# Two transformer blocks on one core: an operand of its own for the first four heads of an attention, the low parts of weights behind a head's step, and the last heads' values two steps later

## The chip, the core and the metric

The program runs on one core of a Trainium2 chip. The metric is device time in microseconds (us) of one execution, and the median of several executions counts. Before the change it is 1293.01 us (three runs, 1292.25 to 1293.03).

## The reference, cut to what matters

The program computes two blocks of a model on 256 tokens of width 1024 (16 more tokens in the first). The change is in one place of the second block, its differential attention. All arithmetic is f32.

```python
q, k, v = split(rmsnorm(h) @ b_w_qkv)        # 8 heads; q and k have two halves of 64 per head, v 128
q, k    = partial_rotary(q), partial_rotary(k)
for each head:
    p0, p1 = softmax(q0 @ k0.T), softmax(q1 @ k1.T)    # causal
    o      = (p0 - lambda * p1) @ v
    o      = rmsnorm(o, subln_g) * (1 - lambda_init)
m = concat(o) @ b_w_o                         # 1024 x 1024
h = h + rmsnorm(m, g_mix_post)
h = h + rmsnorm(sqrelu_mlp(rmsnorm(h)))       # the stage that follows
```

## The kernel before, in words

**One written order, five engines.** `two_blocks` first makes a list of items (`Order.add`), each with the marks (semaphore, value) that it has to wait for. Afterwards each engine walks the same list and issues its own part of every item, so an engine's queue has the order of the list, and an instruction that waits holds up everything behind it on its engine.

**Products.** The 256 tokens are two tiles, t = 0 and 1. Weights come in pieces of 256 rows by 512 columns. A `load` on the SP queue brings one piece into one of four raw buffers. A `split` makes of it a high part (ScalarE, L1909) and a low part, raw minus high (VectorE, L2079), in one of six slots. The raw buffer is free for the next load when the low part is made. A `product` is one piece with one tile: two chunks of 128 rows, three matmuls each, high by high, high by low and low by high (L1793 to L1795). The other operand is `x_t`, a high and a low array of eight chunks of 128 features by 272 tokens; `turn_split` fills four chunks from rows of the token tile: four transposes on TensorE (item `turn`, L1804), the high part on ScalarE (L1915), the low part on VectorE (L2083). `products` walks pieces and tiles in a given order. `release` follows the second tile's product of a piece and calls `split_next` for the piece that takes the slot. While `one_later` is set, the slot is given one piece later, so a piece's high part waits for an earlier product than the one just issued. `tick` follows each product: it runs deferred work and then one step of the running generator in `chores` (every fifth time two).

**The attention around the change.** The pieces of k, q and v for heads 0 to 3 come first (`qkv`), then those for heads 4 to 7 (`qkv_rest`, 24 products, the 860th to the 883rd counting from 0), then the output matrix (`attn_out`, 16 products, from the 884th). `qkv` (L1553) is the epilogue: ScalarE keeps the rows of the bank (`keep`, L1959), VectorE rotates q and k, TensorE and ScalarE transpose them (`lift`, L1804 and L1921). `attend_diff(g)` is the generator for the four heads of group g, on both tiles, so eight head steps numbered i. In its step i it issues, in this order,

- the values of head i - `VALUE_LAG` (`weigh`, L1883), and after the fourth head of a tile `norm_heads`;
- the transposes of head i - `TURN_LAG` (`lift` into a `diff_t` buffer, of which there are three);
- the two scores of head i (`diff_score`: TensorE L1876, VectorE adds the mask and takes the maximum L2414, ScalarE the exponential L2050);
- the join of head i - 1 (`diff_join`: VectorE L2420 and L2422, GpSimd L2513 and L2516).

`TURN_LAG` is 4 and `VALUE_LAG` 6 for both groups. A first value waits until the v rows of both tiles have been kept. `norm_heads` runs ScalarE (squares, L2057), VectorE (L2427 to L2431), GpSimd (L2508) and VectorE again (L2435, L2438), which writes the rows that `turn_heads` then transposes.

Where the turns of group 0 stand is written out by hand behind the last product of `qkv_rest`, since they write the chunks 0 to 3 of `x_t`, which those products still read:

```python
1683    while (1, 0) not in normed:
1684        chore()
1685    for t in TILES:
1686        x_t.forget(t)
1687        turn_heads(t, 0)
```

The turns of group 1 are in its generator, for tile 0 after the value of (t, j) = (1, 1) and for tile 1 two chores after the last value. The first eight products of `attn_out` (884th to 891st) read chunks 0 to 3 of both tiles, the next four chunks 4 to 7 of tile 0, the last four those of tile 1 (L1690, L1691).

Of the kernel before, what the change touches and what calls it, by code (L numbers as in the profile page):

```python
# [150 lines left out]
def plan(w):  # L151
# [50 lines left out]
    "split": ("act", "dve", "pool"), "product": ("pe",), "turn": ("pe", "act", "dve"), "lift": ("pe", "act"),  # L202
# [18 lines left out]
def two_blocks(nc, w, out):  # L221
# [12 lines left out]

    h_t = sb("h_t", [P, KC, KEYS])
# [16 lines left out]
    early = ExitStack()  # L252
    fa_raw = sb("w_fa", [P, KC, HEADS], where=early)
# [35 lines left out]
    def tick(width=COLS):  # L289
# [11 lines left out]
        for _ in range(2 if ticks[0] % 5 == 0 else 1):  # L301
            if chores:
                chore()

# [15 lines left out]

    def split_next(engine="dve"):
# [4 lines left out]
        splits.append(add("split", source=raw[:, n % RAW_SLOTS, :, 0:b.n], hi=w_hi[:, slot, :, 0:b.n],  # L326
                          lo=w_lo[:, slot, :, 0:b.n], engine=engine, mark=(f"split.{engine}", split_count[engine]),
                          freed=released[n - SPLIT_SLOTS] if n >= SPLIT_SLOTS else ()))
        if len(loads) < len(stream):
            load_next()  # L330
# [40 lines left out]
    def split_wanted(n):  # L371

        if len(splits) <= n and last_use:
            released.append(last_use.pop())
            advance()

# [68 lines left out]
    def products(blocks, x, epilogue, lead=SPLIT_SLOTS, tail=SPLIT_SLOTS, skew=0, order_of=None):  # L445
# [6 lines left out]
        def go(b, j, t):  # L452
            if t not in b.tiles:
                return
            operand, k0 = x(b)
# [868 lines left out]


# [199 lines left out]
    diff_t = Ring([rsb(f"diff_t{i}", [P, 2, P]) for i in range(3)])  # L1525
# [111 lines left out]
    def attend_diff(g):  # L1637
# [4 lines left out]
        for i in range(len(heads) + VALUE_LAG):  # L1642
            if i >= VALUE_LAG:
                while len(v_marks[g]) < 2:
                    yield
                t, hd = heads[i - VALUE_LAG]
                if t not in o_banks:
                    o_banks[t] = banks.take()
                bank, freed = o_banks[t]
                dt_, mark = turned.pop(i - VALUE_LAG)  # L1650
# [3 lines left out]
                              ready=(mark, *v_marks[g]), bank_freed=freed if j == 0 else ())  # L1654
# [3 lines left out]
                if g == 1 and (t, j) == (1, 1):  # L1658
                    turn_heads(0, 1)
# [6 lines left out]
            if i < len(heads) + VALUE_LAG - 1:  # L1666
                yield
        if g == 1:
            for _ in range(2):
                yield  # L1670
            turn_heads(1, 1)

    def turn_heads(t, g):
        item = turn_split(row[t][:, HALVES[g]], t, 4, x_t, 4 * g, normed[t, g])
        row_free[t] = (item.on("pe"),)

    TURN_LAG, VALUE_LAG = 4, 6
# [5 lines left out]
    while (1, 0) not in normed:  # L1683
        chore()
    for t in TILES:
        x_t.forget(t)
        turn_heads(t, 0)
# [11 lines left out]
    products(stages["attn_out"], lambda b: (x_t, 0), attn_out, order_of=order_of_out)  # L1699
# [373 lines left out]
    def vector_program(dve):  # L2073
        on = Steps(dve, signal["dve_step"])

        def split(it):
            if it.engine == "dve":
                on.wait_ge(signal["split.act"], it.n + 1)
                dve.tensor_tensor(it.lo, it.source, it.hi.bitcast(F32), ALU.subtract).then_inc(signal["split.dve"], 1)  # L2079

# [500 lines left out]
```

## Time and profile before

| | |
|---|---|
| median of three runs | 1293.01 us |
| the profiled execution's own time | 1287.82 us |
| its span | 1286.1 us |
| TensorE matmul busy | 1232.4 us, 96% |
| VectorE, ScalarE, GpSimd busy | 790.4, 653.2, 100.5 us |
| granted TensorE clock, mean over the span | 0.989 |
| DMA | 218.5 MB, mean 170 GB/s |

The span is the time between the first and the last instruction of the execution that the profiler took; 1.7 us lie around it. That execution was 5.2 us shorter than the median of the three others. Times in the trace count from the start of the span. A matmul's record covers its passage through the pipeline, so that neighbours overlap; how fast they follow each other is read from their starts.

### The profile page before, as it was taken

Reading aid. Unit: us, or ns where it says so; the run is one execution under the profiler, and the core shown is the slowest. Engines: PE = TensorE matmul, PEld = TensorE weight load, DVE = VectorE, ACT = ScalarE, POOL = GpSimd, SP = SyncE. Lnnn points to the kernel's source line nnn. Section 1 sums busy time; section 2 is a strip of 40 time slices with the busy share of each in tenths; the row PEclk is TensorE's granted clock in tenths of the full one; section 3 lists DMA queues with packets and bytes.
Section 4 is the critical chain, followed back from the end, with each engine's and each line's share of the span. In section 5 each row is a group of like instructions: output and inputs, shape, how many; then the busy total and the mean of one; then the engine's idle time right before and its main releaser. Section 6 shows DMA issues by size and latency. Waiting matters only on the chain.

```text
span 1286.1 us, 18705 instructions
## 1 busy us (share of the span) xinstructions
PE 1232.4 (96%) x7425; PEld 1061.1 (83%) x7425; DVE 790.4 (61%) x1237; ACT 653.2 (51%) x1025; POOL 100.5 (8%) x139
## 2 busy tenths in 40 slices
PE   7999999998999999999999999998899789999997
PEld 7999999685677899988787999887677568998876
DVE  6565654377666756644767765546867457664456
ACT  6454443554555645443664655444566436554434
POOL 3000001031000000000101000002104211000010
PEclk9999999998999999999999999999999899999999
DMA  8575555362335547555555654665563326556642
GB/s 239 182 231 178 162 185 157 108 198 84 99 110 170 186 142 255 187 169 192 193 191 165 224 184 166 213 189 152 183 205 115 104 66 229 181 173 205 190 136 99
DMA packets 112615, 218.52 MB, mean 170 GB/s; under 512 B 7314, under 2 KB 12450, under 8 KB 112400
## 3 DMA queue, kind: packets, MB, share of 16 engines
q1 hardware_dynamic: 111248, 214.62, 52.6%
q0 software_dynamic: 1280, 2.71, 1.2%
q8 instruction: 59, 0.97, 0.3%
q14 instruction: 28, 0.23, 0.1%
HBM read 216.22 MB, written 1.08 MB: 169 GB/s over the span
## 4 chain that ended last, share of the span: by engine, by line
PE 75%; DVE 10%; ACT 6%; issue 5%; DMA 2%; POOL 2%; DVEq 0%; POOLq 0%; SPq 0%; ACTq 0%
PE bank L1793 24%; PE bank L1795 24%; PE bank L1794 24%; DVE weights_lo L2079 3%; ACT weights_hi L1909 3%; PE bank L1804 2%; DVE h L2144 1%; ACT prob L1983 1%; ACT prob L2050 1%; DVE row L2104 1%; ACT squares L1928 1%; DVE prob L2294 0%; DVE prob L2414 0%; DMA h<-in_x 0%; DMA weights_raw<-in_b_w_qkv 0%
## 5 line engine op out<-in xcount | busy, mean ns | idle before, releaser
L2079 DVE TENSOR_TENSOR weights_lo<-weights_raw,weights_hi 128x1024 fp32r<-128x1024 f32 (+1 forms) x391 | 462.6, 1197 | 313.6 <-ACT weights_hi L1909 312.3
L1909 ACT ACTIVATE weights_hi<-weights_raw 128x1024 fp32r<-128x1024 f32 (+1 forms) x396 | 403.3, 1033 | 307.5 <-PE bank L1795 276.5
L1793 PE MATMUL bank<-x_t_hi,weights_hi 128*128 128x256 f32 (+1 forms) x1088 | 309.6, 285 | 1.8 <-DVE weights_lo L2079 1.8
L1795 PE MATMUL bank<-x_t_hi,weights_lo 128*128 128x256 f32 (+1 forms) x1088 | 307.4, 283 | 0.0
L1794 PE MATMUL bank<-x_t_lo,weights_hi 128*128 128x256 f32 (+1 forms) x1088 | 307.0, 282 | 0.0
L1793 PE MATMUL bank<-weights_hi,x_t_hi 128*128 128x512 f32 (+3 forms) x584 | 238.5, 408 | 12.4 <-DVE x_t_lo L2083 7.3
L1794 PE MATMUL bank<-weights_lo,x_t_hi 128*128 128x512 f32 (+3 forms) x584 | 229.3, 393 | 0.0
L1795 PE MATMUL bank<-weights_hi,x_t_lo 128*128 128x512 f32 (+3 forms) x584 | 228.7, 392 | 0.0
L1793 PEld LDWEIGHTS bank<-x_t_hi,weights_hi 128*128 128x128 f32 x1088 | 205.1, 189 | 2.6 <-DVE weights_lo L2079 2.2
L1794 PEld LDWEIGHTS bank<-x_t_lo,weights_hi 128*128 128x128 f32 x1088 | 205.5, 189 | 0.1
L1795 PEld LDWEIGHTS bank<-x_t_hi,weights_lo 128*128 128x128 f32 x1088 | 204.9, 188 | 0.0
L1793 PEld LDWEIGHTS bank<-weights_hi,x_t_hi 128*128 128x128 f32 (+1 forms) x584 | 108.8, 186 | 49.5 <-issue 12.3
L1795 PEld LDWEIGHTS bank<-weights_hi,x_t_lo 128*128 128x128 f32 (+1 forms) x584 | 108.6, 186 | 26.9
L1794 PEld LDWEIGHTS bank<-weights_lo,x_t_hi 128*128 128x128 f32 (+1 forms) x584 | 108.9, 186 | 21.2
L1793 PE MATMUL bank<-weights_hi,mlp_hid_hi 128*128 128x512 f32 x256 | 101.8, 398 | 0.0
L1794 PE MATMUL bank<-weights_lo,mlp_hid_hi 128*128 128x512 f32 x256 | 101.5, 396 | 0.0
L1795 PE MATMUL bank<-weights_hi,mlp_hid_lo 128*128 128x512 f32 x256 | 101.4, 396 | 0.0
L2496 POOL TENSOR_TENSOR stats<-stats,minus_half 128x1 f32<-128x1 f32 (+1 forms) x32 | 19.4, 606 | 584.7 <-DVE stats L2095 584.7
L1795 PEld LDWEIGHTS bank<-weights_hi,mlp_hid_lo 128*128 128x128 f32 x256 | 48.2, 188 | 11.7
L1793 PEld LDWEIGHTS bank<-weights_hi,mlp_hid_hi 128*128 128x128 f32 x256 | 48.2, 188 | 11.5
L1794 PEld LDWEIGHTS bank<-weights_lo,mlp_hid_hi 128*128 128x128 f32 x256 | 48.2, 188 | 11.5
L1795 PE MATMUL bank<-ffn_hid_hi,weights_lo 128*128 128x272 f32 x176 | 50.9, 289 | 0.0
(302 smaller groups left out, 1336.6 us busy)
## 6 DMA issues: line engine op xcount, KB each, us to landing
weights_raw<-in_ffn_w_in SPq DMA_DIRECT2D x80, 512.0 KB, 4.5
weights_raw<-in_f_w_up SPq DMA_DIRECT2D x64, 512.0 KB, 4.4
weights_raw<-in_f_w_down SPq DMA_DIRECT2D x64, 512.0 KB, 4.6
weights_raw<-in_ffn_w_out SPq DMA_DIRECT2D x44, 512.0 KB, 4.6
weights_raw<-in_w_in SPq DMA_DIRECT2D x32, 512.0 KB, 3.7
weights_raw<-in_b_w_qkv SPq DMA_DIRECT2D x24, 512.0 KB, 4.5
weights_raw<-in_a_w_in SPq DMA_DIRECT2D x16, 512.0 KB, 5.0
weights_raw<-in_ple_w_gate SPq DMA_DIRECT2D x16, 512.0 KB, 4.5
```

The lines of the kernel that those rows point to most:

```text
L1793: pe.matmul(it.to, sh, mh, start=it.first and i == 0, stop=False)
L1794: pe.matmul(it.to, sh, ml, start=False, stop=False)
L1795: last = pe.matmul(it.to, sl, mh, start=False, stop=it.last and end)
L1804: last = pe.transpose(to, rows, ident[0:n, 0:n])
L1909: act.activation(it.hi, it.source, ACT.Copy).then_inc(signal["split.act"], 1)
L1928: act.activation(it.junk, it.source, ACT.Square, accum_out=it.total).then_inc(signal["square.act"], 1)
L1983: act.activation(it.prob, it.prob, ACT.Exp, bias=it.neg, scale=-1.0, accum_out=it.total).then_inc(signal[f"{it.kind}.act"], 1)
L2050: last = act.activation(it.prob[:, c, :], it.prob[:, c, :], ACT.Exp, bias=it.neg[:, c:c + 1], scale=-1.0, accum_out=it.totals[c])
L2079: dve.tensor_tensor(it.lo, it.source, it.hi.bitcast(F32), ALU.subtract).then_inc(signal["split.dve"], 1)
L2104: dve.tensor_tensor(it.to, it.rows, it.gain, ALU.mult).then_inc(signal["rows.dve"], 1)
L2144: dve.scalar_tensor_tensor(out=it.to, in0=it.part, scalar=it.scale, in1=it.to, op0=ALU.mult, op1=ALU.add).then_inc(signal["add_normed.dve" ...
L2496: pool.tensor_tensor(it.to, it.m, it.half, ALU.pow).then_inc(signal["rsqrt.pool"], 1)
```

## The change

It does four things.

- **An operand of its own.** `h_t` (needed in the first block only) moves to the buffers that are given back early, and `heads_t`, a high and a low array of four chunks by 256 tokens, is made afterwards. `turn_heads(t, 0)` fills it, and the products of `attn_out` on chunks 0 to 3 read it. Its turns are in the generator of group 0 now, at the places that group 1's have (tile 0 behind the value of (1, 1), tile 1 two chores after the last value).
- **VectorE's part of a split later.** While `one_later` is set, the low part is a separate item `split_lo` that is added at the end of `tick`, behind the step of the generator, or where a product needs it.
- **The last heads' values later.** `VALUE_LAG` is 8 for group 1, the ring of `diff_t` has five buffers, and a value waits for the v rows of tiles up to its own only.
- The loop that ran the generator until group 0 was normed is gone.

```diff
@@ two_blocks
-    h_t = sb("h_t", [P, KC, KEYS])
...
     early = ExitStack()
+    h_t = sb("h_t", [P, KC, KEYS], where=early)
@@ tick
         for _ in range(2 if ticks[0] % 5 == 0 else 1):
             if chores:
                 chore()
+        finish_splits()
@@ split_next
+    in_two = deque()
+
+    def finish_splits():
+        while in_two:
+            item = in_two.popleft()
+            add("split_lo", hi=item.hi, lo=item.lo, source=item.source, mark=item.mark, begun=item.n + 1)
+
     def split_next(engine="dve"):
...
+        if not one_later[0]:
+            finish_splits()
-        splits.append(add("split", source=raw[:, n % RAW_SLOTS, :, 0:b.n], hi=w_hi[:, slot, :, 0:b.n],
+        splits.append(add("split", at_once=not one_later[0], source=raw[:, n % RAW_SLOTS, :, 0:b.n], hi=w_hi[:, slot, :, 0:b.n],
...
+        if one_later[0]:
+            in_two.append(splits[-1])
@@ split_wanted
+        if any(item is splits[n] for item in in_two):
+            finish_splits()
@@ go, in products
-            operand, k0 = x(b)
+            operand, k0 = x(b) if order_of is None else x(b, j)
@@ after early.close()
+    heads_t = Operand(sb("heads_t_hi", [P, 4, SEQ], F32R), sb("heads_t_lo", [P, 4, SEQ], F32R))
+    heads_fresh = (*region_marks(), ("forget_loaded", 16))
@@ attention
-    diff_t = Ring([rsb(f"diff_t{i}", [P, 2, P]) for i in range(3)])
+    diff_t = Ring([rsb(f"diff_t{i}", [P, 2, P]) for i in range(5)])
@@ attend_diff
-        for i in range(len(heads) + VALUE_LAG):
-            if i >= VALUE_LAG:
-                while len(v_marks[g]) < 2:
+        for i in range(len(heads) + VALUE_LAG[g]):
+            if i >= VALUE_LAG[g]:
+                t, hd = heads[i - VALUE_LAG[g]]
+                while len(v_marks[g]) < t + 1:
                     yield
-                t, hd = heads[i - VALUE_LAG]
...
-                              ready=(mark, *v_marks[g]), bank_freed=freed if j == 0 else ())
+                              ready=(mark, *v_marks[g][:t + 1]), bank_freed=freed if j == 0 else ())
...
-                if g == 1 and (t, j) == (1, 1):
-                    turn_heads(0, 1)
+                if (t, j) == (1, 1):
+                    turn_heads(0, g)
...
-        if g == 1:
-            for _ in range(2):
-                yield
-            turn_heads(1, 1)
+        for _ in range(2):
+            yield
+        turn_heads(1, g)

     def turn_heads(t, g):
-        item = turn_split(row[t][:, HALVES[g]], t, 4, x_t, 4 * g, normed[t, g])
+        to, c0, fresh = ((heads_t, 0, heads_fresh), (x_t, 4, ()))[g]
+        item = turn_split(row[t][:, HALVES[g]], t, 4, to, c0, normed[t, g], fresh=fresh)

-    TURN_LAG, VALUE_LAG = 4, 6
+    TURN_LAG, VALUE_LAG = 4, (6, 8)
...
     flush()
-    while (1, 0) not in normed:
-        chore()
     for t in TILES:
         x_t.forget(t)
-        turn_heads(t, 0)
...
-    products(stages["attn_out"], lambda b: (x_t, 0), attn_out, order_of=order_of_out)
+    products(stages["attn_out"], lambda b, j: (heads_t if j < half else x_t, 0), attn_out, order_of=order_of_out)
@@ vector_program
         def split(it):
-            if it.engine == "dve":
+            if it.engine == "dve" and it.at_once:
                 on.wait_ge(signal["split.act"], it.n + 1)
                 dve.tensor_tensor(it.lo, it.source, it.hi.bitcast(F32), ALU.subtract).then_inc(signal["split.dve"], 1)
+
+        def split_lo(it):
+            on.wait_ge(signal["split.act"], it.begun)
+            dve.tensor_tensor(it.lo, it.source, it.hi.bitcast(F32), ALU.subtract).then_inc(signal["split.dve"], 1)
```

## Rows read from the trace of the kernel before

**Rows 1.** Waits of TensorE over the whole span: total us, times, longest us.

```profile
PE bank L1804 <- DVE row L2438: 5.1, 2, 2.8
PE bank L1793 <- DVE weights_lo L2079: 4.8, 5, 1.8
PE bank L1883 <- ACT v_rows L1959: 3.7, 1, 3.7
```

**Rows 2.** TensorE's order of time, second group; in brackets idle us before it.

```profile
999.20 1.09 PE L1804 MATMUL bank<-identity,qk_rows 128*128 128x128 f32 x8 [0.43 <-DVE qk_rows L2407]
1001.34 0.49 PE L1876 MATMUL bank<-k_t,q_t 64*128 64x128 f32 x4 [1.05 <-ACT k_t L1921]
...
1019.32 0.77 PE L1883 MATMUL bank<-v_rows,diff_t 128*128 128x128 f32 x2 [3.74 <-ACT v_rows L1959]
...
1024.86 0.47 PE L1793 MATMUL bank<-weights_hi,x_t_hi 128*128 128x512 f32 x1 [1.81 <-DVE x_t_lo L2083]
...
1037.68 0.66 PE L1804 MATMUL bank<-identity,row 128*128 128x128 f32 x4 [2.30 <-DVE row L2438]
...
1046.44 1.09 PE L1804 MATMUL bank<-identity,row 128*128 128x128 f32 x4 [2.83 <-DVE row L2438]
```

**Rows 3.** Busy time, granted clock (PEclk), DMA share and GB/s by stretch.

```profile
963.60:999.20 35.60, 34.31 (x180) 26.19 (x179) 25.12 (x79) 24.27 (x60) 13.25 (x18) 1.00 0.42 130
999.20:1006.00 6.80, 5.75 (x25) 4.11 (x26) 2.28 (x10) 2.30 (x8) 0.00 (x0) 0.75 0.49 160
...
1019.30:1024.80 5.50, 3.74 (x15) 2.54 (x15) 2.46 (x9) 2.33 (x7) 1.65 (x2) 0.70 0.32 98
1024.80:1030.40 5.60, 5.54 (x19) 3.91 (x20) 1.64 (x7) 1.14 (x4) 0.34 (x1) 0.70 0.00 0
...
1037.70:1043.60 5.90, 5.90 (x32) 4.79 (x32) 3.69 (x5) 2.42 (x4) 0.00 (x0) 1.00 0.40 132
1043.60:1049.90 6.30, 3.48 (x12) 2.89 (x12) 3.05 (x6) 1.54 (x2) 1.01 (x1) 0.73 0.11 43
```

**Rows 4.** VectorE's order of time, first group of heads.

```profile
976.92 1.37 DVE L2079 TENSOR_TENSOR weights_lo<-weights_raw,weights_hi 128x1024 fp32r<-128x1024 f32 x1 [1.61 <-ACT weights_hi L1909]
...
983.07 1.45 DVE L2079 TENSOR_TENSOR weights_lo<-weights_raw,weights_hi 128x1024 fp32r<-128x1024 f32 x1 [1.32 <-ACT weights_hi L1909]
...
987.82 0.69 DVE L2438 TENSOR_TENSOR row<-row,subln_g 128x512 f32<-128x512 f32 x1
...
992.37 0.69 DVE L2438 TENSOR_TENSOR row<-row,subln_g 128x512 f32<-128x512 f32 x1
```

**Rows 5.** ScalarE's order of time, both groups of heads.

```profile
979.00 0.51 ACT L2050 ACTIVATE prob<-prob,stats 128x256 f32<-128x256 f32 x1 [1.96 <-DVE stats L2414]
...
983.50 0.59 ACT L2057 ACTIVATE temp<-bank 128x512 f32<-128x512 f32 x1
...
1018.50 0.67 ACT L1959 ACTIVATE v_rows<-bank,stats 128x512 f32<-128x512 f32 x1
```

**Rows 6.** TensorE's order of time, first group of heads and what follows.

```profile
977.10 0.70 PE L1876 MATMUL bank<-k_t,q_t 64*128 64x256 f32 x4 [0.85 <-ACT diff_t L1921]
...
981.05 0.38 PE L1883 MATMUL bank<-v_rows,diff_t 128*128 128x128 f32 x2
...
985.05 0.61 PE L1883 MATMUL bank<-v_rows,diff_t 128*128 128x128 f32 x4
...
987.10 1.05 PE L1883 MATMUL bank<-v_rows,diff_t 128*128 128x128 f32 x8
...
989.39 0.39 PE L1793 MATMUL bank<-weights_hi,x_t_hi 128*128 128x512 f32 x1
...
994.95 0.39 PE L1793 MATMUL bank<-weights_hi,x_t_hi 128*128 128x512 f32 x1
```

**Rows 7.** GpSimd's order of time, joins of the first group.

```profile
982.26 0.74 POOL L2516 TENSOR_TENSOR diff<-prob 128x256 f32<-128x256 f32 x1
...
983.98 1.14 POOL L2516 TENSOR_TENSOR diff<-prob 128x256 f32<-128x256 f32 x1
```

More of the change, by code:

```diff
@@ L201 @@
     "load": (), "gain": (), "fetch": (), "store": (), "region": (),
-    "split": ("act", "dve", "pool"), "product": ("pe",), "turn": ("pe", "act", "dve"), "lift": ("pe", "act"),
+    "split_lo": (), "split": ("act", "dve", "pool"), "product": ("pe",), "turn": ("pe", "act", "dve"), "lift": ("pe", "act"),
     "square": ("act",), "rsqrt": ("dve", "pool"), "first_mean": ("dve",), "rows": ("dve",), "gained": ("dve",),
@@ L1649, in attend_diff @@
                 bank, freed = o_banks[t]
-                dt_, mark = turned.pop(i - VALUE_LAG)
+                dt_, mark = turned.pop(i - VALUE_LAG[g])
                 j = hd - 4 * g
@@ L1665, in attend_diff @@
                 joined[i - 1] = join(*scored.pop(i - 1), heads[i - 1][0])
-            if i < len(heads) + VALUE_LAG - 1:
+            if i < len(heads) + VALUE_LAG[g] - 1:
                 yield
-        if g == 1:
-            for _ in range(2):
-                yield
-            turn_heads(1, 1)
+        for _ in range(2):
+            yield
+        turn_heads(1, g)
     def turn_heads(t, g):
-        item = turn_split(row[t][:, HALVES[g]], t, 4, x_t, 4 * g, normed[t, g])
+        to, c0, fresh = ((heads_t, 0, heads_fresh), (x_t, 4, ()))[g]
+        item = turn_split(row[t][:, HALVES[g]], t, 4, to, c0, normed[t, g], fresh=fresh)
         row_free[t] = (item.on("pe"),)
-    TURN_LAG, VALUE_LAG = 4, 6
+    TURN_LAG, VALUE_LAG = 4, (6, 8)
     normed = {}
@@ L2438, in norm_heads @@
             dve.tensor_tensor(it.to, it.to, it.gain, ALU.mult).then_inc(signal["norm_heads.dve"], 1)
-        work = {"split": split, "turn": turn, "rsqrt": rsqrt, "first_mean": first_mean, "rows": rows, "turn_columns": turn_columns,
+        work = {"split": split, "split_lo": split_lo, "turn": turn, "rsqrt": rsqrt, "first_mean": first_mean, "rows": rows, "turn_columns": turn_columns,
                 "columns_split": columns_split, "diagonals": diagonals, "gate_silu": gate_silu, "residual": residual,
```

## The prediction, made before the changed kernel ran

> **What bounds the kernel now.** I read the waits of TensorE first, over the whole span. Most are of one kind, the next operand's rows at a stage's end, and the change touches few of them: the rows of normed heads (5.1 us) and the v rows (3.7 us) lie in the attention [rows 1]. The low parts of weights hold TensorE for 4.8 us in all, none of it there. So I went through TensorE's order of time in the attention. Its six idle stretches from 998 us on, in the second group of heads, are the argument [rows 2]: 0.43 and 1.05 us before the first scores, 3.74 for the v rows of tile 1, 1.81 for the low part of the first heads' operand, 2.30 and 2.83 for the two turns of the second group. Third, the table of stretches with the granted clock [rows 3]. From 963.6 to 999.2 TensorE is busy 34.31 of 35.60 us at full clock; then the mean clock falls four times, to 0.75, 0.70, 0.70 and 0.73. There are two levels, 2.4 and 1.2 GHz, so one minus the mean, times the length, is what a fall costs at most: 1.70 us (6.8 x 0.25), 1.65, 1.68 and 1.70. The falls stand at or soon after idle stretches, yet none is seen in 1037.7 to 1043.6, right behind 2.30 us of idleness: I can't derive them, only price them.
>
> The reader is to see that these waits are chains, not busy engines. VectorE's low part waits 1.61 us for ScalarE's high part [rows 4], the scores behind it on VectorE are long there, and ScalarE in turn sits 1.96 us until VectorE has done them [rows 5]. Each queue's head waits for the other's.
>
> **The change, part by part.**
>
> *(a) Low parts behind the head's step.* VectorE now does the scores before it waits for ScalarE. No instruction is added: 1.37 us (as long as in [rows 4]) moves behind some 1 us of score and ratio work. Going through the three queues by hand from 970 us, ScalarE's exponentials start 1.8 to 2 us earlier, the 1.96 us of [rows 5]. TensorE's 0.85 us wait for a transposed head [rows 6] goes, since ScalarE's queue, behind which that copy stood, is ahead by then (the longer ring helps too): 0.85 us gained, bounds 0 and 0.85. At 997 us the rotation of tile 1 no longer stands behind a low part, so the 0.43 us goes. The 1.05 us is mostly ScalarE's four copies of q and k, which stay; I take 0.3 off. Together 0.73, bounds 0 and 1.48.
>
> What is queued behind the new item: the low part is now behind `norm_heads`, in which VectorE waits for ScalarE and GpSimd. The piece split at 983.07 [rows 4] comes about 2.3 us later than now. TensorE first reads it in the 876th product, at 994.95 [rows 6], 10.4 us after it is done now. The raw buffer frees as much later, the SP queue's load with it, and DMA is at 0.42 of its time in that stretch [rows 3]; the next piece for that buffer is wanted four pieces, eight products, later. Hidden; uncovered it would cost 2.3 us for each piece.
>
> *(b) The first turns moved into group 0.* Removed is the place behind the 883rd product, where TensorE idles 1.81 us [rows 2] until high and low part are made; the 884th product will find its operand made 20 us before. Certain: 1.81. The eight transposes themselves move and cost the same. But two waits are added, in a stretch that has none. From the end of the last value of a tile to its turn a chain of five steps on four engines runs. Its length, undisturbed, is that of the second group's tile 1: one product and 2.83 us of idleness lie between [rows 2]; a product is (994.95 - 989.39)/4 = 1.39 us [rows 6]; so 4.2 us.
>
> - Tile 0: from the value at 981.05 (ends 981.3) to behind the value of (1, 1), which starts at 985.05 [rows 6] and whose last two matmuls follow within 0.4 us, TensorE has 4.1 us of work. ScalarE's squares start now at 983.50 [rows 5], 2.2 us after the value, and the rows are done at 988.51 (987.82 + 0.69) [rows 4]. As the change leaves it, ScalarE is ahead by nearly 2 us and TensorE by 0.85, so the squares come about 1 us after the value: 4.2 + 0.9 - 4.1 = 1.0 us of waiting. Bounds: 0, and 3.0 if the rows come as late as now (988.5 - 985.5).
> - Tile 1: the turn comes two products after the last value, 4.2 - 2.8 = 1.4 us of waiting. Bounds 0 and 2.1: now the rows are done at 993.06 [rows 4], 4.9 us after the value's end at 988.15 [rows 6], with a low part of 1.2 us in the chain.
>
> Behind the waiting turn on TensorE stand the next transposes and products, and ScalarE's and VectorE's parts of the turn hold their queues as long; they have been ahead, so I charge nothing further. Added: 2.4 us. On ScalarE the extra wait for `h_t`'s old users is over since the first block: 0.
>
> *(c) Values of the second group later.* Between the 883rd product and the first value there will be a pair of scores and the 884th product. The v rows of tile 0 are enough, and ScalarE's copy for tile 1, at 1018.50 now [rows 5] because it stands behind exponentials that stand behind a low part, is wanted four values later. The 3.74 us goes; it would be 2.1 if TensorE covered only a product and its share. I take 3.74. The ring of five holds the heads in flight. Each later value meets heads that have been joined: GpSimd takes 1.7 us for a head (from one addition to the next, 983.98 - 982.26) [rows 7], a step of TensorE with product (1.39), scores (0.70) [rows 6] and a transpose some 2.2.
>
> *(d) Turns of the second group.* Tile 0's keeps its distance from the last value, two products and two values, about 3.9 us with a transpose. Its chain now has joins on GpSimd and a low part in it; both are gone or earlier, so it is 4.2 plus 0.2 on ScalarE: 0.5 us stays of 2.30. Gained 1.8, bounds 0 and 2.3. Tile 1's turn stays one product behind its value: 2.83 us stay.
>
> *(e) Clock.* Two of the four falls stand at the waits of 3.74 and 1.81 us. With these gone I take both away: 1.65 + 1.68 = 3.3, bounds 0 and 3.3. The fall after 999 and that at the last turn stay in the sum. For the two new waits I assume none, since the 0.85 us wait in the first group and the 2.30 us one show none.
>
> *A shared interface.* At 982.26 GpSimd's addition for a head takes 0.74 us, at 983.98, while the 1.45 us low part runs on VectorE, 1.14 us [rows 7]; such a low part beside GpSimd is 0.23 us over the 1.22 us of most. The Trainium skill, page "GPSIMD Engine Reference", section "8. Key points", says that GpSimd shares its SBUF interfaces with VectorE and that they contend where a VectorE instruction has two SBUF inputs; a low part has, and the trace agrees. That rule speaks against this change: the low part now follows the ratio, just when GpSimd begins the join. By the rows it is 0.4 us for each of the last four heads of a group, 1.6 us if nothing covers it; the sum takes 0, since GpSimd is idle for longer than that between heads.
>
> **Sum.** Gone: 0.85 + 0.73 + 3.74 + 1.81 + 1.8 = 8.9 us of waits and 3.3 of clock, 12.2. Added: 2.4. Net 9.8 us, from the profiled execution's 1287.82 to 1278.0. That execution lies 5.2 below the median of 1293.01; I move the difference over unchanged: **1283.2 us**. All lower bounds together (0 + 0 + 2.1 + 1.8 + 0 - 3.0 - 2.1, no clock) give a loss of 1.2 us; all upper ones, with the fall after 999 gone and the new waits at 0, 15 us gained. A measurement of this kernel can tell about 0.2%, 2.6 us, from no change.
>
> **The rivals.**
>
> - *Late first turn.* The rows of the first heads come as late as now (1.0 becomes 3.0), and the clock falls once behind the new waits, 1.7 us: net 6.1, 1286.9. For it: two falls stand behind idleness of 1.05 and 1.81 us. Against: ScalarE's 1.96 us must go for the scores to move at all. 0.16.
> - *Nothing hidden in group 0 waits.* Both new waits are below 0.5 us altogether and the fall after 999 goes too: 9.8 + 2.0 + 1.0 and some, 1280.5. 0.11.
> - *The shared interface decides*, 1.6 us: 1284.8. For it the 1.14 us row, against it GpSimd's idleness. 0.07.
> - *ScalarE's queue takes the place of the v rows' wait.* A head's step with its product is two exponentials of 0.51 us [rows 5] with the reading of a sum each, a copy and half a high part, which I estimate at 2.3 us, against TensorE's 2.2; if its backlog reappears at the transposed heads, the 3.74 and one fall come back: net 4.4, 1288.6. 0.06. With the late first turn on top net 0.7, 1292.3: no change, 0.06.
> - *Slower: low parts too late.* Place: VectorE's queue behind `norm_heads` and the head's step, sixteen deferred pieces. If TensorE waited for each, at the low part's length of 1.22 us, that is 19.5 us against 9.8 gained: 1302.7. It decides from 0.6 us per piece, which needs the 10.4 us of slack to be used up by the delay or by loads that start late. For it: 4.8 us of such waits elsewhere [rows 1]. Against: 2.3 us of delay. 0.04.
>
> **How the numbers follow.** The forecast has 0.50, the rivals 0.16, 0.11, 0.07, 0.06, 0.06 and 0.04. The range 1280.0 to 1288.0 takes in the forecast, the first three rivals and their bounds, 0.84, and leaves out 0.16. Faster by over 0.2% (below 1290.4): all but the last two, 0.90; within: 0.06; slower: 0.04.
>
> **What would show it.** In the changed profile, the scores on VectorE should stand before the low part, and ScalarE's waits for them be under 1 us; the v rows' wait of 3.74 us and the 1.81 us before the 884th product should be gone; two waits of TensorE for rows, of 1.0 and 1.4 us, should stand near 985 and 991 us, where it had none, and of the second group's one of 0.5 and one of 2.8. The stretch from 963.6 us to the 892nd product (1049.9 now) should be 10 us shorter, and what follows alike. I am wrong if a wait for low weight parts appears there, if the first turns wait over 3 us, or if the clock falls as often as before.

## The result, and the profile after

The changed kernel takes 1278.84 us (median of 4 runs, 1276.52 to 1283.74) against 1293.02 (median of 4, 1292.25 to 1294.84): a ratio of 0.9893, 95% interval 0.9859 to 0.9927. It is faster by 14.2 us, 1.1%, and 1.2 us below the low end of the range. Four executions that differ by 7 us don't fix their median to 1.2 us: the interval of the ratio, times 1293.02, is 1274.8 to 1283.6 us. The profiled execution is the shortest of these four, 1276.52 us with a span of 1274.8, against the 1287.82 of before: 11.3 us less.

The stretch to compare runs from the start of the 860th product to the start of the 900th. It holds all that the change touches; I call it **the attention** below. It took 100.47 us before (962.27 to 1062.74) and takes 88.68 now. What follows the 900th product lasts 223.3 or 223.4 us in every profile of this study, before and after. What lies ahead of the attention is 0.45 us longer now. So all of the gain is in the attention, 11.8 us.

The table of stretches of the kernel after; columns are the stretch, its length, busy time of TensorE, of its weight loads, of VectorE, ScalarE and GpSimd with their counts, the granted clock, the DMA share and GB/s.

```profile
962.72:1051.40 88.68, 80.66 (x417) 61.30 (x416) 58.12 (x162) 53.34 (x131) 31.58 (x37) 1.00 0.36 111
963.60:999.20 35.60, 32.85 (x172) 24.69 (x172) 23.88 (x72) 23.69 (x59) 14.67 (x18) 1.00 0.40 121
999.20:1006.00 6.80, 5.65 (x35) 4.68 (x34) 3.80 (x14) 3.82 (x9) 0.00 (x0) 1.00 0.43 141
...
1015.60:1025.00 9.40, 9.36 (x49) 6.83 (x47) 6.27 (x17) 7.07 (x21) 8.67 (x8) 1.00 0.38 114
1025.00:1035.00 10.00, 9.41 (x52) 7.97 (x52) 5.84 (x10) 4.58 (x7) 1.57 (x2) 1.00 0.41 122
1035.00:1045.00 10.00, 7.18 (x34) 5.76 (x33) 4.43 (x8) 2.40 (x7) 1.01 (x1) 1.00 0.26 89
```

It answers to [rows 3]: the clock is 1.00 in every line, where four stretches had 0.70 to 0.75. And TensorE's order of time in the kernel after; in brackets the idle time ahead of the instruction and what ended it.

```profile
986.46 0.66 PE L1819 MATMUL bank<-identity,row 128*128 128x128 f32 x4 [1.18 <-DVE row L2457]
...
993.86 0.66 PE L1819 MATMUL bank<-identity,row 128*128 128x128 f32 x4 [1.44 <-DVE row L2457]
...
1004.37 0.49 PE L1891 MATMUL bank<-k_t,q_t 64*128 64x128 f32 x4 [1.15 <-ACT k_t L1936]
...
1025.59 0.44 PE L1819 MATMUL bank<-identity,diff 128*128 128x128 f32 x2 [0.62 <-POOL diff L2535]
...
1029.56 0.60 PE L1819 MATMUL bank<-identity,row 128*128 128x128 f32 x4
...
1038.08 0.66 PE L1819 MATMUL bank<-identity,row 128*128 128x128 f32 x4 [2.82 <-DVE row L2457]
...
1051.40 0.47 PE L1808 MATMUL bank<-weights_hi,x_t_hi 128*128 128x512 f32 x1 [0.67 <-DVE x_t_lo L2102]
```

These and 0.67 us at the end are all its waits over 0.2 us in the attention, 7.88 us; before they were 13.70, the six of [rows 2], the 0.85 of [rows 6] and the one of 0.69 at the end. The reader is to see four things. The v rows' 3.74 us and the 0.43 ahead of the last rotated rows are gone, and so is the 1.81 ahead of the 884th product. Two waits for heads' rows stand where none was, 1.18 and 1.44 us. The turn of the second group's tile 0 (1029.56) has no bracket: 2.30 became nothing. And a wait that I had not foreseen has come in, 0.62 us for GpSimd's join.

Why the queues moved is seen on VectorE and ScalarE, in the first group of heads. VectorE:

```profile
976.32 0.42 DVE L2433 CUSTOM_DVE_ANT_0 prob<-bank,causal_neg_between_zeros 128x256 f32<-128x256 f32 x1 [1.40 <-PE bank L1891]
...
978.76 1.72 DVE L2098 TENSOR_TENSOR weights_lo<-weights_raw,weights_hi 128x1024 fp32r<-128x1024 f32 x1
...
985.72 0.69 DVE L2457 TENSOR_TENSOR row<-row,subln_g 128x512 f32<-128x512 f32 x1
...
993.11 0.69 DVE L2457 TENSOR_TENSOR row<-row,subln_g 128x512 f32<-128x512 f32 x1
```

ScalarE:

```profile
974.57 0.51 ACT L2065 ACTIVATE prob<-prob,stats 128x256 f32<-128x256 f32 x1 [1.07 <-DVE stats L2433]
...
977.13 0.51 ACT L2065 ACTIVATE prob<-prob,stats 128x256 f32<-128x256 f32 x1 [0.36 <-DVE stats L2433]
```

Two heads' scores (977.68 the second) go by before the low part at 978.76, which waits for nothing. In [rows 4] a low part stood ahead of the scores and had itself waited 1.61 us. The exponential that waited 1.96 us in [rows 5] now waits 1.07, the next one 0.36. The rows for the first turn are ready at 986.41 (985.72 + 0.69), 2.1 us sooner than in [rows 4]. And GpSimd, two lines of the first group and three of the second; the low part of 978.76 runs beside the line at 979.38, another (from 1022.44, 1.50 us) beside the one at 1022.84:

```profile
979.38 1.89 POOL L2532 TENSOR_SCALAR prob<-prob,stats 128x256 f32<-128x256 f32 x1
...
982.07 0.93 POOL L2532 TENSOR_SCALAR prob<-prob,stats 128x256 f32<-128x256 f32 x1
...
1020.29 1.75 POOL L2532 TENSOR_SCALAR prob<-prob,stats 128x256 f32<-128x256 f32 x1 [0.38 <-DVE stats L2441]
...
1022.84 1.90 POOL L2532 TENSOR_SCALAR prob<-prob,stats 128x256 f32<-128x256 f32 x1
1024.81 0.72 POOL L2535 TENSOR_TENSOR diff<-prob 128x256 f32<-128x256 f32 x1
```

The multiplication of a head takes 0.93 us alone and 1.75 to 1.90 beside a low part. The join of the one at 1022.84 ends at 1025.53 (1024.81 + 0.72); it is the one that TensorE waits for at 1025.59.

### The profile page after: what moved, and what is told of

Its sections match the earlier page's. It is cut to its first block, busy times and chain, and to the rows that moved or that the text cites. A ratio compares the mean times of both kernels' runs of the same rounds, so it can differ in the third digit from the quotient of the medians.

```text
span 1274.8 us, 18705 instructions
## 1 busy us (share of the span) xinstructions
PE 1226.6 (96%) x7425; PEld 1057.5 (83%) x7425; DVE 790.8 (62%) x1237; ACT 653.7 (51%) x1025; POOL 105.6 (8%) x139
## 4 chain that ended last, share of the span: by engine, by line
PE 79%; DVE 9%; ACT 5%; issue 4%; POOL 2%; DMA 1%; DVEq 0%; POOLq 0%; SPq 0%; ACTq 0%
PE bank L1808 25%; PE bank L1810 25%; PE bank L1809 25%; PE bank L1819 2%; DVE weights_lo L2094 2%; ACT weights_hi L1924 2%; DVE h L2163 1%; ACT prob L1998 1%; DVE row L2123 1%; PE bank L1891 1%; ACT squares L1943 1%; DVE prob L2313 0%; DMA h<-in_x 0%; DMA weights_raw<-in_ple_w_proj 0%; DMA weights_raw<-in_a_w_in 0%
## 5 line engine op out<-in xcount | busy, mean ns | idle before, releaser
L2094 DVE TENSOR_TENSOR weights_lo<-weights_raw,weights_hi 128x1024 fp32r<-128x1024 f32 (+1 forms) x376 | 443.8, 1195 | 301.3 <-ACT weights_hi L1924 299.9
L1808 PE MATMUL bank<-weights_hi,x_t_hi 128*128 128x512 f32 (+2 forms) x568 | 230.4, 406 | 10.6 <-DVE x_t_lo L2102 5.5
L1809 PE MATMUL bank<-weights_lo,x_t_hi 128*128 128x512 f32 (+2 forms) x568 | 221.8, 390 | 0.0
L1810 PE MATMUL bank<-weights_hi,x_t_lo 128*128 128x512 f32 (+2 forms) x568 | 221.2, 389 | 0.0
L1808 PEld LDWEIGHTS bank<-weights_hi,x_t_hi 128*128 128x128 f32 (+1 forms) x568 | 104.9, 185 | 45.7 <-issue 10.8
L1810 PEld LDWEIGHTS bank<-weights_hi,x_t_lo 128*128 128x128 f32 (+1 forms) x568 | 104.9, 185 | 26.0
L1809 PEld LDWEIGHTS bank<-weights_lo,x_t_hi 128*128 128x128 f32 (+1 forms) x568 | 105.1, 185 | 20.7
```

What stands on the lines that cost most here:

```text
L1808: pe.matmul(it.to, sh, mh, start=it.first and i == 0, stop=False)
L1809: pe.matmul(it.to, sh, ml, start=False, stop=False)
L1810: last = pe.matmul(it.to, sl, mh, start=False, stop=it.last and end)
```

## Experiments

The change has three parts: **A**, VectorE's low parts behind a head's step; **B**, the first heads' turns moved into the first group, with an operand of their own; **C**, the second group's values two steps later, with a ring of five. My theory was that the sum of the prediction holds with a larger term for the clock: waits shorter by 5.8 us, and all four falls gone. A **fall** is a stretch in which the granted clock goes from 2.4 to 1.2 GHz and back. In every profile the low stretches of the attention cost 1.71 us (one minus the clock, times the length) or a whole multiple of it, so joined ones can be counted too. The rivals: one part does nearly all, or the difference is chance in the clock's falls. Below "times" are medians against runs of the kernel before on the same chip, with the 95% interval of the ratio; lengths of the attention are those of one profiled execution each.

### The same kernel again, and each part taken back

**all_parts** is the changed kernel itself, without an edit.

> The changed kernel again, beside the kernels that leave one part out. Theory (waits and the clock that hangs on them): from the first product of qkv_rest to the first of the next stage 88.7 us as in the first profile against 100.5 before, one stretch of low clock or none in it; median 12 to 15 us below the kernel before, and its executions differ from each other by whole falls of the clock, some 2 us of time for 0.0013 of the mean clock. Rival (another part of the kernel has become faster): differences before and behind the attention of over 0.5 us.

1281.44 us against 1294.41: 0.9912 [0.9894, 0.9930]. The attention took 88.69 us with the same waits, 7.87. The profiled execution took 1284.66 us, 8.1 more than the first one, and this stands ahead of the attention whole: it begins at 970.83 instead of 962.72. What differs there is the clock: seven falls ahead of the attention where the first profile has three. So the gain repeats, to 0.01 us in the attention, and the scatter between these two executions lies elsewhere. The rival of chance is out: the intervals of both measurements stay at or below 0.9930.

**without_a** splits as before, high and low part in one item:

```
-        splits.append(add("split", at_once=not one_later[0], ...
+        splits.append(add("split", at_once=True, ...
-        if one_later[0]:
-            in_two.append(splits[-1])
```

> Only the low parts are put back to where they were, behind the high part and ahead of the head's step; turns in group 0 and later values stay. Theory: the first turn waits 3 us instead of 1.2, the second 2.1 instead of 1.4, the waits of 0.85 and 0.43 us come back, and one fall of the clock with them: the attention 4 to 6 us longer than with all parts, 7 to 9 us gained over before. Rival (deferral is of no weight, the queues are ahead anyway): within 1 us of all parts. Rival (the sharing of the interface costs what deferral brings): faster than all parts by 1 us.

1291.29 us: 0.9974 [0.9956, 0.9991]. Most of the gain is gone. The attention is 98.57 us, 9.9 longer than with all parts, where I had expected 4 to 6; no reading on record reached that. Against before 3.1 us are gained, where I had expected 7 to 9. TensorE's order of time:

```profile
993.66 0.91 PE L1817 MATMUL bank<-identity,row 128*128 128x128 f32 x4 [2.92 <-DVE row L2455]
...
1002.64 0.66 PE L1817 MATMUL bank<-identity,row 128*128 128x128 f32 x4 [1.44 <-DVE row L2455]
...
1034.82 0.67 PE L1817 MATMUL bank<-identity,diff 128*128 128x128 f32 x2 [2.21 <-POOL diff L2533]
...
1042.70 0.66 PE L1817 MATMUL bank<-identity,row 128*128 128x128 f32 x4 [0.34 <-DVE row L2455]
...
1051.28 0.66 PE L1817 MATMUL bank<-identity,row 128*128 128x128 f32 x4 [2.82 <-DVE row L2455]
```

The first turn waits 2.92 us instead of 1.18. And there are 2.21 us at 1034.82 for a join, where the wait was 0.62: GpSimd has itself been idle, for a ratio of VectorE, whose queue has a low part ahead of it that waits for ScalarE's high part.

```profile
1030.52 1.27 DVE L2092 TENSOR_TENSOR weights_lo<-weights_raw,weights_hi 128x1024 fp32r<-128x1024 f32 x1 [2.20 <-ACT weights_hi L1922]
1033.03 0.93 POOL L2530 TENSOR_SCALAR prob<-prob,stats 128x256 f32<-128x256 f32 x1 [2.33 <-DVE stats L2439]
```

Of the 0.85 and 0.43 us that I expected back, 0.59 came. Waits are 12.94 us, 5.1 more; the mean clock is 0.95, with three falls, and the other 4.8 us go with them.

**without_b** puts the first heads' turns back behind the products of the stage, into `x_t`:

```
-                if (t, j) == (1, 1):
-                    turn_heads(0, g)
+                if g == 1 and (t, j) == (1, 1):
+                    turn_heads(0, 1)
...
+    while (1, 0) not in normed:
+        chore()
     for t in TILES:
         x_t.forget(t)
+        turn_heads(t, 0)
```

> Only the turns of the first four heads are put back behind the last product of qkv_rest, into x_t, with all 16 products of attn_out reading x_t. Theory: the waits of 1.18 and 1.44 us in the first group go and the 1.81 us before the 884th product comes back, 0.8 us shorter in waits, and a fall of the clock or none behind the 1.81 us: between 0.8 us less and 1 us more than all parts. Rival (the own operand is what brings the gain): 4 us or more above all parts.

1284.08 us: 0.9931 [0.9915, 0.9947]; the attention 91.14 us, 2.5 longer, which is neither the theory (at most 1 us longer) nor the rival (4 us or more). Against before, one wait has grown clearly:

```profile
1022.82 0.47 PE L1812 MATMUL bank<-weights_hi,x_t_hi 128*128 128x512 f32 x1 [2.72 <-DVE x_t_lo L2106]
```

The wait ahead of the 884th product is 2.72 us, not the 1.81 of [rows 2]: with A and C the engines seem to reach that place with nothing left to do, which no run isolates. The turns' 1.18 and 1.44 us are gone, so the waits are 7.74 us, 0.1 less than with B. What B saves in this profile is two falls of the clock (mean 0.96 without it).

**without_c** has lag 6 for both groups, a ring of 3, and values that wait for the v rows of both tiles:

```
-                while len(v_marks[g]) < t + 1:
+                while len(v_marks[g]) < 2:
-    TURN_LAG, VALUE_LAG = 4, (6, 8)
+    TURN_LAG, VALUE_LAG = 4, (6, 6)
```

> Only the last heads' values are put back to a lag of 6 with a ring of three and a wait for the v rows of both tiles. Theory: the wait for the v rows comes back, but shorter than 3.74 us, since ScalarE no longer stands behind late exponentials: about 2 us, the 2.3 us wait of the second group's first turn about 1.5, and one fall of the clock: 4 to 6 us above all parts. Rival (the deferral alone had removed the v rows' wait): within 1.5 us of all parts.

1284.76 us: 0.9935 [0.9919, 0.9951]; the attention 92.18 us, 3.5 longer. The v rows' wait is back, but as 1.33 us (1021.63) and not 3.74: A had already taken 2.4 of it. The turn of tile 0 waits 1.21, and one fall is back. The theory had 4 to 6 us and about 2 us for the v rows, the rival at most 1.5: the length lies between them. The intervals of without_b and without_c both overlap that of all_parts.

### Each part alone

**only_a** (without B and C), **only_b** (without A and C) and **only_c** (without A and B) join the edits above.

> The kernel before with the low parts deferred and nothing else. Theory (the deferral frees the queues, the other two parts only add to it): the attention 94 to 96 us against 100.5 before, with the v rows' wait at 1.3 us instead of 3.7 and that before the 884th product at 1.8 to 2.7. Rival (the parts need each other): 98 us or more.

> The kernel before with the own operand and the turns in group 0 and nothing else. Theory: the first turn waits 2.9 us as without the deferral above, the second 1.4, and the 1.81 us goes, while the v rows' wait stays: the attention 101 to 104 us, as long as before or longer. Rival (the own operand pays by itself): below 99.5 us.

> The kernel before with the values of the second group two steps later, the ring of five and the wait by tile, and nothing else. Theory: the v rows' wait goes, but GpSimd's joins are late without the deferral, and TensorE waits about 2 us for them: the attention 96 to 99 us. Rival (the later values bring their 3.7 us by themselves): 96 us or less.

| | us | ratio | attention | waits | mean clock |
|---|---|---|---|---|---|
| only_a | 1286.13 | 0.9945 [0.9919, 0.9971] | 93.19 | 9.61 | 0.96 |
| only_b | 1294.67 | 1.0015 [1.0002, 1.0027] | 103.28 | 16.26 | 0.93 |
| only_c | 1290.49 | 0.9984 [0.9966, 1.0003] | 95.00 | 11.62 | 0.96 |

The median of before was 1292.84 on that chip. A alone shortens the attention by 7.3 us against the first profile of before, to 93.19 where I had expected 94 to 96. B alone makes it 2.8 longer: the two turns are moved to where their rows are not ready. TensorE's order of time in only_b:

```profile
992.00 1.11 PE L1817 MATMUL bank<-identity,row 128*128 128x128 f32 x4 [2.92 <-DVE row L2455]
...
1000.94 0.66 PE L1817 MATMUL bank<-identity,row 128*128 128x128 f32 x4 [1.44 <-DVE row L2455]
...
1028.32 0.46 PE L1896 MATMUL bank<-v_rows,diff_t 128*128 128x128 f32 x2 [3.84 <-ACT v_rows L1972]
...
1042.74 0.76 PE L1817 MATMUL bank<-identity,row 128*128 128x128 f32 x4 [2.73 <-DVE row L2455]
```

2.92 and 1.44 us are B's price, against the 1.81 us that it saves; the v rows' wait stayed. (One of its ten runs took 4215 us; the ratio is made without it.) For C alone the theory failed, since no join is waited for and the attention is 95.00 us, in the rival's band. The wait for v rows is 0.63 us, and part of the time that it freed is lost at the next place.

```profile
1020.10 1.06 PE L1821 MATMUL bank<-identity,row 128*128 128x128 f32 x8 [0.63 <-ACT v_rows L1976]
1026.51 0.77 PE L1810 MATMUL bank<-weights_hi,x_t_hi 128*128 128x512 f32 x1 [5.34 <-DVE x_t_lo L2104]
```

5.34 us ahead of the 884th product, where [rows 2] has 1.81: the turns of the first heads now come when, it seems, their queues are full. But the profiled execution of only_c was its shortest, 4.0 us below its median, so 95.00 us flatters it: by the times C alone gives 0.2%, and its interval includes no change.

All eight kernels with and without the three parts are there, so what a part adds can be read beside each set of others (attention in us by one profile each, for before by its first, in brackets by the ratios of times, in %, good to about 0.3):

| beside | A saves | B saves | C saves |
|---|---|---|---|
| nothing | 7.3 (0.6) | -2.8 (-0.2) | 5.5 (0.2) |
| one other | B: 11.1 (0.8), C: 3.9 (0.5) | A: 1.0 (0.1), C: -3.6 (0.1) | A: 2.1 (0.1), B: 4.7 (0.4) |
| both others | 9.9 (0.6) | 2.5 (0.2) | 3.5 (0.2) |

A pays everywhere. By the attention's length B loses without A and pays beside it. C shortens the attention beside any set of others and doesn't need B; beside A the steps of B and C are no larger than the uncertainty of the times.

### Is before's attention always the same?

**before_again** is the kernel before without an edit, for a second profile.

> The kernel before once more, for a second profile. Theory (the attention repeats itself, the rest of the difference between executions is falls of the clock elsewhere): the attention 100.5 us again, within 1.7 us for a fall more or less, with the same six waits of 0.43, 1.05, 3.74, 1.81, 2.30 and 2.83 us; what differs from the first profile stands before it, as low stretches of 3.4 us. Rival (the attention itself varies): waits that differ by over 0.5 us.

```profile
965.64:1068.58 102.94, 89.11 (x417) 67.19 (x416) 57.77 (x162) 53.25 (x131) 26.63 (x37) 0.90 0.30 97
```

The waits are the same ones, 13.83 us in all (v rows 3.83, 884th product 1.51, turns 2.73 and 2.82). But the clock fell six times where it had fallen four times, the mean is 0.90, and the attention lasted 102.94 us, 2.5 more; I had expected 100.5 within 1.7. This execution took 1293.65 us, 5.8 more than the profiled one of [rows 3]; the other 3.4 stand ahead of the attention, where it has four falls instead of three. So the first profile of before was a lucky draw, and some of its luck lay in the stretch that the change removes.

### What is left in the turns

**later_turns** moves three of the four turns about two products further from their values: both of the first group, and tile 1's of the second. Tile 0's of the second stays.

```
-                if (t, j) == (1, 1):
+                if (t, j) == ((1, 3), (1, 1))[g]:
...
-        for _ in range(2):
+        for _ in range((4, 4)[g]):
```

> All parts, and the turns later: group 0's tile 0 behind the last value instead of the value of (1, 1), its tile 1 two chores later still, and the second group's tile 1 two chores later, between the products of attn_out on tile 0. Theory: the waits of 1.18, 1.44 and 2.82 us are the chain's length less the products ahead of the turn, so two more products (2.8 us) cover them: the attention 88.7 - 1.2 - 1.4 - 2.6 = 83.5 us, median about 5 us below all parts. Rival (the wait moves): the operand of tile 1 is then late for the 896th product and 1 to 2 us come back as a wait for its low part. Rival (ScalarE and VectorE were held in step by those waits): waits for scores or joins appear in the second group.

1275.91 us against 1292.84: 0.9869 [0.9851, 0.9886]; the attention 82.83 us, waits 2.44. The waits of 1.18, 1.44 and 2.82 us are gone and no other has grown: 5.4 of the 5.9 us gained are theirs. So they were pure distance between the value and its turn.

**later_by_tile** also lets the scores of a tile wait for that tile's keys and queries alone:

```
-                   ..., ready=tuple(turned_qk[hd // 4]),
+                   ..., ready=tuple(turned_qk[hd // 4][:2 * (t + 1)]),
```

> Later turns, and a score waits for the q and k of tiles up to its own instead of both. Theory: of the 1.15 us before the second group's first score about 1.0 goes, since the copies for tile 0 are done two copies of 0.5 us earlier: the attention 81.8 us against 82.8, the median 1 us below later turns. Rival (ScalarE's queue holds the exponential behind the copies in any case): the wait goes and comes back as a late join, 82.8 us.

1273.80 us against 1292.46: 0.9856 [0.9841, 0.9872], the lowest ratio of the study, though its interval overlaps that of later_turns. TensorE's waits over 0.2 us and the clock:

```profile
1027.07 0.44 PE L1819 MATMUL bank<-identity,diff 128*128 128x128 f32 x2 [0.62 <-POOL diff L2535]
...
1050.10 0.47 PE L1808 MATMUL bank<-weights_hi,x_t_hi 128*128 128x512 f32 x1 [0.67 <-DVE x_t_lo L2102]
```

```profile
968.49:1050.10 81.61, 80.15 (x417) 61.34 (x416) 57.16 (x162) 53.00 (x130) 31.52 (x37) 1.00 0.38 119
```

The 1.15 us for `k_t` is gone, and 80.15 of 81.61 us are busy. Two waits are left, 1.29 us.

### Where the low part stands

Two experiments asked whether the 0.62 us for a join is the price of a low part on VectorE beside GpSimd, and whether there is slack for a low part.

**low_before_ratio** calls `finish_splits()` between the scores and the ratio, so that the low part is begun before GpSimd's work.

> All parts, but in a head's step the low part stands between the scores and the ratio of the head before, so that it no longer runs beside the start of that head's join on GpSimd. Theory (the shared interface stretches joins, which costs 0.6 us once): multiplications on GpSimd at 0.92 us instead of up to 1.90, each begun 1.2 us later, the wait of 0.62 us about the same, the attention within 0.7 us of 88.7. Rival (contention is what the time hangs on): 87.5 us or less. Rival (the low part there waits for ScalarE's high part again): 91 us or more.

1283.78 us: 0.9933 [0.9915, 0.9952]; the attention 91.86 us. Expected were 88.7, give or take 0.7: missed. The third reading on record (91 us or more, since the low part waits for ScalarE's high part again) has the length, but such waits stand only in the second group, 0.49 us (1021.53) and 0.74 (1028.87). In the first group no multiplication is slowed any more, since the join cannot begin until its ratio, behind the low part, is there. But it begins later, and the first turn waits 2.14 us instead of 1.18. In the second group a multiplication still takes 1.89 us, and the join's wait comes twice, 0.64 and 0.62. The place ahead of the ratio is worse by 3.2 us in these profiles, 1.6 of it waits and the rest with one fall; the ratios' intervals overlap. It does not isolate the contention.

**low_one_piece_later** leaves one low part in the queue until the next product:

```
-    def finish_splits():
-        while in_two:
+    def finish_splits(left=0):
+        while len(in_two) > left:
```

> All parts, and one low part is always left over for the end of the next tick. This is the rival of the prediction in which low parts come too late, pushed further by 1.5 to 2.3 us each. Theory (10 us of slack): the attention 88.7 us within 0.7 and no wait for low parts in it. Rival (slack used up): waits for weights_lo before products of qkv_rest or attn_out, over 0.5 us a piece, 95 us or more.

1283.53 us: 0.9930 [0.9910, 0.9950]; the attention 91.65 us. There is no wait for a low part anywhere in it, so the slack claimed is there, with a whole product to spare. But the expectation, within 0.7 us, was missed at the end of the stretch. VectorE:

```profile
1051.71 1.22 DVE L2098 TENSOR_TENSOR weights_lo<-weights_raw,weights_hi 128x1024 fp32r<-128x1024 f32 x1
1052.85 1.22 DVE L2094 TENSOR_TENSOR weights_lo<-weights_raw,weights_hi 128x1024 fp32r<-128x1024 f32 x1
1053.98 0.14 DVE L2118 TENSOR_SCALAR stats<-stats 128x1 f32<-128x1 f32 x1
1054.04 0.68 DVE L2159 TENSOR_TENSOR temp<-bank,gains 128x512 f32<-128x512 f32 x1
1054.64 0.68 DVE L2102 TENSOR_TENSOR x_t_lo<-bank,x_t_hi 128x512 fp32r<-128x512 f32 x1
```

The low part left over and the next one stand together ahead of the low part of the stage's operand, which TensorE wants: it waits 1.80 us instead of 0.67 ahead of the 900th product. Another 0.34 us stands at tile 0's turn (1030.87), and one fall of the clock makes up the rest.

### The lengths together

Attention against waits over 0.2 us and falls, one profiled execution each:

| | attention | waits | falls | attention less waits |
|---|---|---|---|---|
| before | 100.47 | 13.70 | 4 | 86.8 |
| before_again | 102.94 | 13.83 | 6 | 89.1 |
| only_b | 103.28 | 16.26 | 4 | 87.0 |
| without_a | 98.57 | 12.94 | 3 | 85.6 |
| only_c | 95.00 | 11.62 | 2 | 83.4 |
| only_a | 93.19 | 9.61 | 2 | 83.6 |
| without_b | 91.14 | 7.74 | 2 | 83.4 |
| without_c | 92.18 | 9.78 | 1 | 82.4 |
| low_before_ratio | 91.86 | 9.48 | 1 | 82.4 |
| low_one_piece_later | 91.65 | 9.27 | 1 | 82.4 |
| after, all_parts | 88.7 | 7.9 | 0 | 80.8 |
| later_turns | 82.83 | 2.44 | 0 | 80.4 |
| later_by_tile | 81.61 | 1.29 | 0 | 80.3 |

The last column is work at the clock that was granted: 80.3 to 80.8 us with no fall, and about 1.3 to 1.6 for each fall (the 1.71 us less what falls on time in which TensorE was idle anyway). With the waits these two terms give every length of the table to within 1 us.

## Why the prediction was right, and where it failed

**The sign and the mechanism held.** Deferral put the scores ahead, the v rows' wait and the 1.81 us went, two waits for rows came, nothing of the low parts came late, and the rest of the kernel is unchanged. One sign was missed by little: ScalarE's wait for the scores is 1.07 us, where it was to be under 1. Term by term, in the profiled executions:

- *(a)* The 0.85 and 0.43 us went, as said. The 0.3 taken off the 1.05 us was wrong: that wait is 1.15 now. ScalarE's four copies set it alone, and the first scores ask for the keys of both tiles, as later_by_tile shows. The cover of the low parts, 10.4 us of slack, held; low_one_piece_later even took a product more of it.
- *(b)* 1.81 us gone; added 1.0 and 1.4, measured 1.18 and 1.44. The chain of 4.2 us was the right ruler: two more products of distance removed both.
- *(c)* 3.74 us gone, as taken. But in C's account it is too much: A alone cuts it to 1.32. Behind the other two parts C is worth 3.5 us in all.
- *(d)* 2.30 became nothing where I left 0.5. The 2.83 stayed, 2.82.
- *A shared interface* was charged nothing for 0.4 us per head. The cost is larger: 0.97 us for the head at 1022.84 (1.90 against 0.93), and GpSimd is not idle long enough between heads there: 0.38 us before the multiplication at 1020.29 and nothing before that at 1022.84. By these rows 0.62 us of it shows on TensorE; no run removes it alone. The rule of the Trainium skill, page "GPSIMD Engine Reference", section "8. Key points", that VectorE instructions with two SBUF inputs contend with GpSimd, agrees with this row; the rival built on it, 1.6 us, was too dear: behind the other slowed multiplications TensorE waits for no join.

The waits together fell by 5.8 us, where the sum had 6.5 (8.9 less 2.4). That is 0.7 short.

**The first step that failed is (e), the clock, by 2.7 us.** I took away two falls of four, 3.3 us, and left "the fall after 999 and that at the last turn" in the sum. All four went: 11.79 us of length less 5.82 us of waits leaves 5.97 for the clock, 2.7 over the term. The two that I left stood at waits which are still there, 1.15 and 2.82 us, and there the clock did not fall; nor did it at 1.18 and 1.44. The step tied each fall to the wait beside it. The experiments show that the number falls with the waits of the whole stretch, from 6 or 4 at 13.7 us to none at 7.9 and below, though not strictly: 7.74 us of waits without B had two. Which waits call a fall stays open. With 0.7 too much for the waits and 0.45 lost ahead of the attention, this step brings the profiled execution from the 1278.0 of the sum to the measured 1276.5.

**The second, and by size the larger, is "I move the difference over unchanged".** 2.9 us of the miss of 4.4 are its. The profiled execution of before lay 5.2 us below its median, that of after lies 2.3 below, and that of all_parts, the same kernel, 3.2 above. One execution's distance from the median is a draw, and no property of the kernel that can be carried over. The second profile of before shows what such a difference is made of: waits alike, more falls, some of them inside the stretch that the change clears. A difference made so isn't carried over by a kernel that no longer has them. The range went the same way: the term's own upper bound was 3.3 us, one rival let the fall after 999 go as well and none the one at the last turn, and all of them stood 5.2 us higher. So it ended at 1280.0. Two of its own numbers spoke for a lower end. The bounds of the terms together gave 15 us of gain, 1278.0. And the sum of the rival *Nothing hidden in group 0 waits* is too small: it puts 1.0 us for the fall after 999, which the prediction prices at 1.70; 9.8 + 2.0 + 1.7 is 13.5 us, 1279.5.

The miss of the range is small beside the scatter. All ten executions of the changed kernel, those of all_parts included, have a median of 1280.9 us, inside the range. The two steps above failed all the same: the clock by 2.7 us, and the 5.2 us carried over by 2.9 us in one profiled execution of the kernel and by 8.4 in the other.

**What the prediction got by luck.** It had A as a means, 1.6 us of waits by its own terms, and found the gain in B and C. The parts' worth is the other way round: A is worth the most by the attention's length, alone and beside the others, and B loses time alone. By the times A alone gives 0.6% of the 0.9 to 1.1% of all three. In the sum this hid, since the terms went by waits and not by parts, and the waits of (b) to (d) had been worked out with A in place.

## What to carry to other kernels

Where an engine's in-order queue has a waiting instruction ahead of ready ones, put the waiting one behind them before moving anything else: here that was worth more than two other moves together, and one of those lost time without it. A turn, or any consumer at the end of a chain over four engines, is placed by the chain's length against the work between; here 4.2 us, and two more products of distance took away the three waits that were left. Before a profiled execution's distance from the median is carried over, look at where the clock falls in it: what lies in the stretch that changes may go with it.

## What the runs showed of the hardware

The number of falls of the granted clock in one stretch is not a property of the program alone: the kernel before had four in one execution and six in another, with each wait the same to within 0.5 us. Nor is the wait beside a fall enough: 2.83 us of idleness had one before, 2.82 us has none after. Twelve profiles have this wait of 2.81 to 2.83 us at the last turn; a fall stands at it in eight of them and none in four (after, all_parts, only_c, low_before_ratio).

A multiplication of 256 columns on GpSimd (one tensor and a value for each partition) took 0.93 us alone and 1.75 to 1.90 beside a VectorE subtraction with two inputs of 1024 columns, which itself took up to 1.72 instead of 1.22. Of 128 columns it took 0.61 alone and 1.43 at most.
